# The last products of two recurrent states, moved to the gap at the norm of a gated FFN

**Trace summary.** One profiled execution on the slowest core, in us unless ns is written; L12 is line 12 of the kernel. 1 busy time (PEld: TensorE's weight loads), 2 busy tenths in 40 slices (PEclk: granted clock), 3 DMA queues, 4 the chain that ended last, 5 costly groups with the idle time before them and its releaser, 6 DMA issues.

```text
span 541.0 us, 10419 instructions; the slowest of 8 cores (538.6 to 541.0 us)
## 1 busy us (share of the span) xinstructions
PE 512.9 (95%) x4291; PEld 493.1 (91%) x4291; DVE 336.7 (62%) x777; ACT 121.5 (22%) x210; POOL 49.5 (9%) x63
## 2 busy tenths in 40 slices
PE   1789999999999999999999999999998999999995
PEld 0469989999999999989998899999998999999995
DVE  2651528987989798999876954565665353352223
ACT  3202345501120101324345233231201000001000
POOL 0000000001020102222561320000000000000000
PEclk9989999999999999999999899999999999999998
DMA  8999999998422312222220125999999999999951
GB/s 233 334 341 319 323 330 336 314 329 75 132 85 73 102 56 78 79 79 78 79 79 20 31 69 150 326 327 310 331 313 338 342 299 346 346 314 314 331 207 40
DMA packets 35743, 116.41 MB, mean 215 GB/s; under 512 B 6000, under 2 KB 8176, under 8 KB 35568
## 3 DMA queue, kind: packets, MB, share of 16 engines
q1 hardware_dynamic: 35696, 115.75, 67.7%
HBM read 113.90 MB, written 1.84 MB: 214 GB/s over the span
## 4 chain that ended last, share of the span: by engine, by line
PE 81%; DMA 9%; DVE 7%; ACT 1%; issue 1%; SPq 1%; DVEq 0%; ACTq 0%
PE Z L614 45%; DMA w_raw<-wall 9%; PE FV L682 5%; PE FV L678 5%; PE FV L677 5%; PE FV L653 4%; PE FV L654 4%; PE FV L658 4%; PE M L719 2%; PE M L729 1%; DVE dec L1227 1%; PE Z L629 1%; PE M L715 1%; DVE fp L1229 1%; DVE w_lo L977 1%
## 5 line engine op out<-in xcount | busy, mean ns | idle before, releaser
L614 PE MATMUL Z<-h,w_raw 128*128 128x132 f32 (+1 forms) x1168 | 142.8, 281 | 2.5 <-DMA w_raw<-wall 1.2
L614 PEld LDWEIGHTS Z<-h,w_raw 128*128 128x128 f32 x1168 | 139.7, 189 | 4.2 <-DMA w_raw<-wall 1.6
L1093 DVE SCALAR_TENSOR_TENSOR y<-ext,vec,y 128x162 f32<-128x162 f32 x240 | 75.3, 384 | 0.0
L614 PE MATMUL Z<-h,w_more 128*128 128x132 f32 x560 | 64.1, 276 | 0.0
L614 PEld LDWEIGHTS Z<-h,w_more 128*128 128x128 f32 x560 | 63.5, 190 | 0.0
L677 PE MATMUL FV<-w_hi,hp_hi 128*128 128x256 f32 x224 | 55.2, 284 | 0.0
L678 PE MATMUL FV<-w_hi,hp_lo 128*128 128x256 f32 x224 | 54.9, 283 | 0.0
L653 PE MATMUL FV<-hp_hi,w_hi 128*128 128x448 f32 x128 | 49.2, 384 | 0.4 <-ACT w_hi L832 0.4
L654 PE MATMUL FV<-hp_lo,w_hi 128*128 128x448 f32 x128 | 47.6, 372 | 0.0
L678 PEld LDWEIGHTS FV<-w_hi,hp_lo 128*128 128x128 f32 x224 | 43.0, 192 | 0.0
L677 PEld LDWEIGHTS FV<-w_hi,hp_hi 128*128 128x128 f32 x224 | 42.9, 192 | 0.0
(11 more groups left out here) (198 smaller groups left out, 694.0 us busy)
## 6 DMA issues: line engine op xcount, KB each, us to landing
w_raw<-wall SPq DMA_DIRECT2D x134, 512.0 KB, 15.6
w_more<-wall SPq DMA_DIRECT2D x62, 512.0 KB, 18.7
xp<-xp_in SPq DMA_DIRECT2D x4, 896.0 KB, 19.5
w_more<-wall SPq DMA_DIRECT2D x5, 384.0 KB, 18.4
w_raw<-wall SPq DMA_DIRECT2D x3, 384.0 KB, 18.6
cbc<-cbc_in SPq DMA_DIRECT2D x1, 1024.0 KB, 16.1
xt<-xt_in SPq DMA_DIRECT2D x1, 648.0 KB, 7.8
x<-xt_in SPq DMA_DIRECT2D x1, 528.0 KB, 18.4
```

What stands on the lines that cost most here:

```text
L614: last = mm(out, w[:, kt, :], moving(b, kt), start=kt == 0 and kk == 0, stop=kt == nk - 1 and ends_group(b), skip_group_check=True)
L1093: st.tell(V.scalar_tensor_tensor(out, x, w, out, ALU.mult, ALU.add), conv_step)
```

**Starting point.**

| | us |
|---|---|
| median of 3 runs | 541.9 |
| the profiled execution, its own time | 542.82 |
| the profiled execution, span of its slowest core | 541.0 |
| PE busy | 512.9 (95%) |
| DVE busy | 336.7 (62%) |
| ACT busy | 121.5 (22%) |
| POOL busy | 49.5 (9%) |

**Task.**

```python
b = jnp.cumsum(gc, axis=2)
o_inter = jnp.einsum('nhtk,nhkv->nhtv', qc * jnp.exp(b), s)
...
s_new = jnp.exp(b_last[:, :, 0, :])[..., None] * s + jnp.einsum(
    'nhsk,nhsv->nhkv', kc * jnp.exp(b_last - b), vc)
...
x = x + g1 * merged
h2 = rmsnorm(x, norm_ffn_w) * (1.0 + sc2) + sh2
gg, uu = jnp.split(h2 @ w_ffn_in, 2, axis=-1)
x = x + g2 * ((jax.nn.silu(gg) * uu) @ w_ffn_out)
```

**Change tried.** The fills sv 0, sv 1 and st 0 move to the norm ahead of the FFN, behind x2n; their additions on VectorE come three steps later. The fill st 1 moves into the FFN, after its sixth block. The products of ones there go from 14 to 4. k7 1 moves from the last forget head to the output gates and gets a place of its own. The multiplication of S0 by its decay moves from sv to sa, that of S from st to ob. The values of the sample's tokens get a buffer for each half, and their block form (vblk) is made in the output projection. Both states are stored later, in the FFN.

```diff
+GAP_FILLS = (("sv", 0), ("sv", 1), ("st", 0))
...
     dve(MIDS_AT[f[0]], "sa", 0)
-    dve(MIDS_AT[f[1]], "sv", 0)
     FILLS_AT[f[2]] += [("oa", 0, "act"), ("k7", 0, "act")]
     levels(1, [places[f[h]] for h in range(3, 7) for places in (MIDS_AT, FILLS_AT)])
     dve(MIDS_AT[f[5]], "ob", 0)
-    dve(FILLS_AT[f[5]], "st", 0)
     dve(FILLS_AT[f[5]], "sa", 1)
-    dve(MIDS_AT[f[6]], "sv", 1)
     MIDS_AT[f[7]] += [("oa", 1, "act")]
-    FILLS_AT[f[7]] += [("k7", 1, "act")]
+    FILLS_AT[OG0 + 4] += [("k7", 1, "act")]
     dve(FILLS_AT[OG0 + 5], "ob", 1)
-    dve(FILLS_AT[OG0 + 6], "st", 1)
...
     FILLS_AT[FFN0 - 1] += [("x2n", 0, "act")]
+
+    for name, r in GAP_FILLS:
+        dve(FILLS_AT[FFN0 - 1], name, r)
+    dve(FILLS_AT[FFN0 + 5], "st", 1)
...
+FILL_LAG.update({fill: 3 for fill in GAP_FILLS})
...
-WARM_AT = {2 * NJ - 3: 2, 2 * NJ - 2: 1, 2 * NJ - 1: 1, 2 * NJ: 3, FFN0: 14}
+WARM_AT = {2 * NJ - 3: 2, 2 * NJ - 2: 1, 2 * NJ - 1: 1, 2 * NJ: 3, FFN0: 4}
...
-                if b == O0 + 8:
+                if b == FFN0 + 40:
 
                     sp.wait_ge(*emptied("st", 1))
                     sp.wait_ge(*emptied("sv", 1))
...
                 elif name == "sv":
-                    pe.wait_ge(*emptied("sa", r))
-                    last = mm(bank[:, :], ktok_s[:, :], vblk[:, :, :].rearrange("p h v -> p (h v)"), start=True, stop=True)
+                    pe.wait_ge(vblk_made, r + 1)
+                    last = mm(bank[:, :], ktok_s[:, r, :], vblk[r][:, :, :].rearrange("p h v -> p (h v)"), start=True, stop=True)
...
                     pe.wait_ge(lvl_ready, (LV + 1) * (r + 1))
-                    if r:
-                        pe.wait_ge(*emptied("st", 0))
...
-                        last = mm(bank[:, i * P:(i + 1) * P], ktok_own[:, i, :], vtok[:, HH * r + i, :], start=True, stop=True)
+                        last = mm(bank[:, i * P:(i + 1) * P], own_keys(r)[:, i, :], vtok[:, HH * r + i, :], start=True, stop=True)
...
                 elif name == "sa":
                     wait(*filled(name, r))
-                    if r:
-
-                        wait(*filled("st", r - 1))
...
+                    st.do(V.tensor_tensor(S0[:, heads(r), :], S0[:, heads(r), :], bc(tots[2][:, :, OWN >> 2], P), ALU.mult))
                     st.settle()
                     st.do(V.tensor_reduce(os_[:, :, :], E[:, :, :, :], AX.X, ALU.add))
-                    st.do(V.tensor_tensor(vblk[:, :, :], vtok_s[:, :].unsqueeze(1).to_broadcast([HH * LS, HH, P]),
-                                          bmask[:, :].unsqueeze(2).to_broadcast([HH * LS, HH, P]), ALU.mult))
...
                 elif name == "sv":
                     wait(*filled(name, r))
                     s0 = S0[:, heads(r), :]
-                    st.do(V.tensor_tensor(s0, s0, bc(tots[2][:, :, OWN >> 2], P), ALU.mult))
-                    st.settle()
                     st.tell(V.tensor_tensor(s0, s0, bank[:, :].rearrange("p (h v) -> p h v", h=HH), ALU.add), evac)
                 elif name == "ob":
...
+                    st.do(V.tensor_tensor(oo, oo, bank[:, :].rearrange("p (h t) -> p h t", h=HH), ALU.add))
+                    s = S[:, heads(r), :]
+                    st.tell(V.tensor_tensor(s, s, bc(tots[LV][:, :, 0], P), ALU.mult), evac)
                 elif name == "st":
                     wait(*filled(name, r))
                     s = S[:, heads(r), :]
-                    st.do(V.tensor_tensor(s, s, bc(tots[LV][:, :, 0], P), ALU.mult))
-                    st.settle()
...
+                if t == O0 + 2:
+                    for r in range(2):
+                        st.tell(V.tensor_tensor(vblk[r][:, :, :], vtok_s[:, r, :].unsqueeze(1).to_broadcast([HH * LS, HH, P]),
+                                                bmask[:, :].unsqueeze(2).to_broadcast([HH * LS, HH, P]), ALU.mult), vblk_made)
...
-                    wait(*emptied("sv" if lv == 1 else "st", r - 1))
+                    wait(*emptied("sa" if lv == 1 else "ob", r - 1))
```

More of the change, by code:

```diff
@@ L376, in program @@
     ks, vs = new("ks", [P, HH, LS]), new("vs", [P, HH, LS])
-    ktok_s, vtok_s = new("ktok_s", [HH * LS, P]), new("vtok_s", [HH * LS, P])
-    vblk = at("vblk", [HH * LS, HH, P], F32, where["ktok_own"])
+    ktok_s, vtok_s = new("ktok_s", [HH * LS, 2, P]), new("vtok_s", [HH * LS, 2, P])
+    vblk = [at(f"vblk{r}", [HH * LS, HH, P], F32, where[n]) for r, n in enumerate(("fp", "dec"))]
     bmask = new("bmask", [HH * LS, HH])
@@ L408, in program @@
     halo_masked, conv_step, hist_copied = sem("halo_masked"), sem("conv_step"), sem("hist_copied")
-    kt_made, fp_made = sem("kt_made"), sem("fp_made")
+    kt_made, fp_made, vblk_made = sem("kt_made"), sem("fp_made"), sem("vblk_made")
     own_made, lvl_ready, e_made = sem("own_made"), sem("lvl_ready"), sem("e_made")
@@ L499, in early_rows, with own_keys @@
         return OWN // 2 if lv == LV - 1 else OWN
+    def own_keys(r):
+        return ktok[:, 0:HH, :] if r else ktok_own[:, :, :]
     def total(lv, r, n):
@@ L884, in fill @@
                     wait(*filled(name, r))
-                    st.tell(A(ktok_own[:, :, :].rearrange("p h c -> p (h c)"), bank[:, :], ACT.Copy), m_evac["act"])
+                    st.tell(A(own_keys(r).rearrange("p h c -> p (h c)"), bank[:, :], ACT.Copy), m_evac["act"])
                 elif name == "oa":
@@ L1170, in fill @@
                             ALU.mult))
-                    st.do(V.tensor_copy(ktok_s[:, :], bank[0:HH * LS, 128:256]))
-                    st.do(V.tensor_copy(vtok_s[:, :], bank[0:HH * LS, 256:384]))
+                    st.do(V.tensor_copy(ktok_s[:, r, :], bank[0:HH * LS, 128:256]))
+                    st.do(V.tensor_copy(vtok_s[:, r, :], bank[0:HH * LS, 256:384]))
+                    st.do(V.tensor_tensor(S0[:, heads(r), :], S0[:, heads(r), :], bc(tots[2][:, :, OWN >> 2], P), ALU.mult))
                     st.settle()
                     st.do(V.tensor_reduce(os_[:, :, :], E[:, :, :, :], AX.X, ALU.add))
-                    st.do(V.tensor_tensor(vblk[:, :, :], vtok_s[:, :].unsqueeze(1).to_broadcast([HH * LS, HH, P]),
-                                          bmask[:, :].unsqueeze(2).to_broadcast([HH * LS, HH, P]), ALU.mult))
                     st.settle()
@@ L1189, in fill @@
                     oo = o[:, heads(r), 0:OWN]
-                    st.tell(V.tensor_tensor(oo, oo, bank[:, :].rearrange("p (h t) -> p h t", h=HH), ALU.add), evac)
+                    st.do(V.tensor_tensor(oo, oo, bank[:, :].rearrange("p (h t) -> p h t", h=HH), ALU.add))
+                    s = S[:, heads(r), :]
+                    st.tell(V.tensor_tensor(s, s, bc(tots[LV][:, :, 0], P), ALU.mult), evac)
                 elif name == "st":
```

**Outcome.** Change in run time: -0.63%.

The kernel after took 539.46 us (median of 6 runs) against 543.22 us for the kernel before in the same comparison (median of 6). The ratio is 0.9937, 95% interval 0.9914 to 0.996: about 3.4 us faster by the ratio. Forecast were 539.0 us and 2.9 us. One execution of each kernel fell into a slow state of the chip (600.08 us before; 623.29 us after, where cores 4 to 7 show a mean granted clock of 0.81 to 0.85) and is left out of the ratio.

A forecast was written before the change was run, and what follows sets the result against it. TensorE was taken to set the time around the change. The terms 4.4 - 1.1 - 0.4 gave 2.9 us saved, for a forecast of 539.0 us, between 537.2 and 541.2 us.

The forecast's parts named there:

- That 4.4 us of products leave stretches without slack: In forget heads and output gates, state products sv (2.2 us) and st (2.2 us) leave full TensorE stretches, saving 4.4 us.
- That the waits for VectorE in the forget heads stay the same or fall a little: In the forget heads, VectorE keeps the decay multiplications but loses additions; waits unchanged or slightly shorter, no size in the sum.
- The one st fill that comes back in the FFN: In the FFN, one st product returns to TensorE's path and costs 1.1 us.
- That the fill of the gap and the four tiles behind it end 0.4 us after h2 is ready: At the FFN's norm, a 4.2 us fill replaces 3.29 us of ones; with four gate tiles it overruns h2 by 0.4 us.
- The rival, that the DMA has no room for an earlier TensorE and that the stores hold up weights: In the FFN, full DMA and 1 MB of state stores delay weights some 3 us; kernel takes 542.8 us; held unlikely.

**Why the prediction came out as it did.**

The main cause of the outcome is TensorE's time. The last products of both states stood in the forget heads and the output gates, where TensorE had almost no wait to put them in. Taken out, they shorten these stretches from 127.7 + 10.9 to 123.5 + 10.5 us on a core with full clock; with idle products of the same size put back there, and everything else as after, the stretches took 126.8 + 11.3 us and the kernel 544.08 us, 1.0034 times before: none of the gain was left.

Point by point:

- *That 4.4 us of products leave stretches without slack* held, a little too large: the products put back cost 3.3 + 0.9 = 4.2 us. The 4.4 us were busy times, and the busy time of a group counts the tail of its last record, which the next group overlaps: on core 0 of before, sv in the seventh forget head shows 1.12 us, and the next products start 1.05 us after it.
- *That the waits for VectorE in the forget heads stay the same or fall a little* held: the transposes' wait for fp fell from 0.7 to 0.3 us. With the 4.2 us this makes the 4.7 us by which the two stretches shrank, within rounding.
- *The one st fill that comes back in the FFN*, put at 1.1 us, was 0.9 us: on core 0 of after it starts at 417.74 and the next block at 418.62 us, and with the moved products left out the stretch behind the norm is 0.9 us shorter.
- *That the fill of the gap and the four tiles behind it end 0.4 us after h2 is ready* is the step that failed, on every core. The fill was put at 4.2 us, again from busy times; on a core with full clock it took 3.80 us (core 0, from the start of sv to the first gate block). The ones of before took 3.12 us, so the fill is 0.7 us longer, as long as TensorE had waited for h2 there (0.71 us). So on six of eight cores the overrun was nothing: the stretch behind the norm grew by 0.9 us, which the st fill in the FFN explains alone. On the other two it was about 1.4 us, because the granted clock fell to half during the fill (0.50 from 407 to 410 us on core 7, and 5.39 us for the same fill). The prediction took the filler's price as its length at full clock and never asked whether it keeps the clock up, as the products of ones did: with only four of them and nothing in the place of the other ten, the clock fell on all eight cores and the kernel before took 1.0034 times its time.
- *The rival, that the DMA has no room for an earlier TensorE and that the stores hold up weights*, did not come about: from 421 to 461 us TensorE was busy for 40.00 of 40.00 us, with the DMA at 0.99. The stores were issued in this stretch, at 443.3 and 444.7 us on core 7, and landed about 20 us later; from 440 to 470 us TensorE was busy for 30.00 of 30.00 us as well. The rival's price of 542.8 us was also 0.5 us more than its own terms give: 541.9 us with the saving lost and 0.4 us of overrun make 542.3 us.

The sum was 2.9 us, the measured gain about 3.4 us. With the measured terms it is 4.2 - 0.9 - 0 + 0.5 = 3.8 us for a core that keeps its clock; the 0.5 us is what stayed of the gain in the two stretches with TensorE's time put back. That the measured 539.46 us lies so near the forecast 539.0 us is partly luck: the forecast took 2.9 us from 541.9 us, while the kernel before took 543.22 us in the comparison. What the sum also left out is a loss in the kernel before: on two of eight cores, the slowest among them, the clock had fallen in the seventh forget head and cost 1.5 us. Windows of core 3 of before:

```profile
305.00:307.00 2.00, 1.60 (x13) 1.57 (x14) 1.90 (x3) 0.60 (x1) 0.06 (x1) 1.00 0.00 0
307.00:309.00 2.00, 2.00 (x7) 1.20 (x7) 2.00 (x3) 0.42 (x2) 2.00 (x2) 0.78 0.00 0
309.00:311.00 2.00, 2.00 (x7) 1.74 (x7) 1.86 (x5) 2.00 (x6) 0.91 (x2) 0.50 0.49 57
```

After the change no core lost its clock there; two lost it in the gap. The slowest core sets the time, so in the two profiled executions one fall stood against the other (1.5 against 1.4 us), and the net on the slowest core, about 4 us, came near the 3.8 us of a core that had neither. That too is luck, as the sum had neither fall in it.

**What to carry to other kernels.**

Work that nobody waits for is worth its full length when it moves from a stretch where the bounding engine has no slack into a wait of that engine; look for such a wait beside the idle products that keep it busy, and reckon with stage times, not busy shares. When real work takes the place of idle products, it also takes over their second task: compare the granted clock behind the gap on every core, not on the slowest alone. A filler of few rows is worth a trial with all rows: making sv 128 rows tall, with zeros, cost no time here, and no core of eight lost its clock, though one profile of it does not show that the rows were the cause.

**What the runs showed of the hardware.**

TensorE's clock can fall while the records show the engine busy. On core 7 of after TensorE waited 0.69 us at the norm until 404.34 us; then it was busy for 1.00 of 1.00 us from 405 to 406 us, all of it in the products of 16 rows and 512 columns; from 406 to 407 us the granted clock was at a mean of 0.79, then at 0.50. Six of the eight cores ran the same instructions without a fall. With 128 rows in the same place, behind the same wait, with the same columns and nearly the same time (1.88 against 2.01 us), the clock stayed at 1.00 on all eight cores. That the few rows let it fall is likely by these counts and not shown. The two levels agree with what the Trainium skill states in "TensorE: Matmul & The Clock Gate", Part 1: a clock gate with two states, 1.2 and 2.4 GHz; whole stretches here show 0.50 or 1.00.

The same fall in the seventh forget head came on 4 of 16 cores where the old order of the products stood (before, and before with four ones), each time behind a wait of 0.7 us for fp and a 16-row product. Core 3 of before shows both, ahead of the fall at about 308.1 us:

```profile
305.39 0.63 PE L715 MATMUL M<-ident,fp 128*128 128x128 f32 x4 [0.71 <-DVE fp L1229]
305.86 1.00 PE L729 MATMUL M<-q,k 128*128 128x64 f32 x8
306.79 1.12 PE L744 MATMUL M<-vblk,ktok_s 16*128 16x512 f32 x2
```

It came on none of 32 cores where the real sv was gone, among them the eight of the kernel with idle products put back, which has a product of 16 rows in that place but a wait of 0.3 us. In the second forget head the same 16-row product stood behind no wait that the timeline marks, and the clock stayed at 1.00 on all 24 cores that had it there. So in the forget heads the 16-row product alone did not bring the fall; whether the wait alone would was not tried.
